# Queries, keys and values: VectorE sums and rotates each tile's queries before it takes the tile's keys and values

**Profile.** One profiled execution on the slowest core, in us unless ns is written; L12 is line 12 of the kernel. 1 busy time (PEld: TensorE's weight loads), 2 busy tenths in 40 slices (PEclk: granted clock), 3 DMA queues, 4 the chain that ended last, 5 costly groups with the idle time before them and its releaser, 6 DMA issues. The chain is left out here.

```text
span 2953.9 us, 34232 instructions
## 1 busy us (share of the span) xinstructions
PE 2664.0 (90%) x12244; PEld 2034.3 (69%) x12244; DVE 1490.2 (50%) x1840; ACT 1113.5 (38%) x1461; POOL 812.7 (28%) x685
## 2 busy tenths in 40 slices
PE   4999899999999799958999799999999989699887
PEld 3899566677668677746777455557777868677665
DVE  4196342222123578855466544433542443677775
ACT  3011443000012377752344344441332232377775
POOL 1242332212122133312100233323332312134444
PEclk7999899999999799978899899999999999799998
DMA  3110112111105487842522233332111123598985
GB/s 95 30 50 22 33 43 63 43 43 50 36 22 179 170 286 231 273 131 86 213 64 65 75 84 75 74 86 67 50 36 50 50 94 123 194 329 305 320 321 185
DMA packets 209415, 350.52 MB, mean 119 GB/s; under 512 B 40376, under 2 KB 159496, under 8 KB 189608
## 3 DMA queue, kind: packets, MB, share of 16 engines
q1 hardware_dynamic: 191824, 315.60, 32.0%
q0 software_dynamic: 17280, 33.60, 4.9%
q10 hardware_dynamic: 216, 0.07, 0.0%
HBM read 326.80 MB, written 72.48 MB: 135 GB/s over the span
## 5 line engine op out<-in xcount | busy, mean ns | idle before, releaser
L2078 DVE TENSOR_TENSOR moe_run_w_low_up<-moe_run_w,moe_run_w_high_up 128x2048 fp32r<-128x2048 f32 x116 | 265.4, 2289 | 127.7 <-ACT moe_run_w_high_up L1911 118.6
L1911 ACT CAST moe_run_w_high_up<-moe_run_w 128x2048 fp32r<-128x2048 f32 x116 | 221.2, 1906 | 114.1 <-DMA moe_run_w<-w_gate 63.9
L1848 PE MATMUL moe_run_up<-moe_run_w_high_up,moe_run_xT_high 128*128 128x512 f32 x464 | 192.6, 415 | 14.0 <-issue 13.7
L1848 PE MATMUL moe_run_up<-moe_run_w_low_up,moe_run_xT_high 128*128 128x512 f32 x464 | 184.0, 397 | 0.0
L1848 PE MATMUL moe_run_up<-moe_run_w_high_up,moe_run_xT_low 128*128 128x512 f32 x464 | 183.9, 396 | 0.0
L1394 DVE TENSOR_TENSOR merge_gated<-merge_branch,merge_gate 128x512 f32<-128x512 f32 x48 | 33.2, 691 | 280.9 <-ACT merge_gate L1378 280.7
L1257 ACT ACTIVATE mla_probs<-mla_scores 128x512 f32<-128x512 f32 x192 | 94.1, 490 | 174.6 <-PE mla_scores L1189 91.6
L1378 ACT ACTIVATE merge_gate<-merge_gates 128x512 f32<-128x512 f32 x48 | 28.7, 598 | 347.2 <-PE merge_branch L122 347.2
L1202 PE MATMUL mla_out<-mla_probs,mla_v 128*65 128x512 f32 (+3 forms) x384 | 150.4, 487 | 0.0
L134 PE MATMUL moe_run_down<-moe_run_w_high_down,moe_run_hT_high 128*128 128x512 f32 x232 | 98.3, 424 | 39.7 <-issue 36.0
L2078 DVE TENSOR_TENSOR moe_run_w_low_down<-moe_run_w,moe_run_w_high_down 128x2048 fp32r<-128x2048 f32 x58 | 132.3, 2281 | 0.0
(11 more groups left out here) (556 smaller groups left out, 7401.2 us busy)
## 6 DMA issues: line engine op xcount, KB each, us to landing
moe_run_w<-exp_w SPq DMA_DIRECT2D x72, 1024.0 KB
moe_run_w<-w_gate SPq DMA_DIRECT2D x34, 1024.0 KB
moe_run_w<-w_up SPq DMA_DIRECT2D x34, 1024.0 KB
moe_run_w<-w_down SPq DMA_DIRECT2D x34, 1024.0 KB
out_h<-x SPq DMA_DIRECT2D x16, 512.0 KB, 4.5
v<-out_v SPq DMA_DIRECT2D x16, 512.0 KB, 2.9
mla_raw_q_then_weights<-w_in SPq DMA_DIRECT2D x16, 512.0 KB, 3.9
rnn_raw<-w_in SPq DMA_DIRECT2D x16, 512.0 KB
```

The lines of the kernel that those rows point to most:

```text
L1848: last = pe.matmul(up[p][:], a, w, start=(h == 0 and k == 0), stop=(h == 1 and k == 3 * HK - 1))
L1911: act.copy(hi[p][j], raw[p][j][:]).then_inc(s_hi[j], 1)
L2078: dve.tensor_tensor(lo[p][j], raw[p][j][:], hi[p][j].bitcast(F32), ALU.subtract).then_inc(s_lo[j], 1)
```

**Timings so far.**

| what | value |
|---|---|
| median time of three runs | 2957.4 us |
| profiled execution: time, span | 2955.65 us, 2953.9 us |
| TensorE busy over the span | 2664.0 us (90%) |
| VectorE, ScalarE busy over the span | 1490.2 us (50%), 1113.5 us (38%) |
| 1543 to 1566 us (a middle tile): TensorE, VectorE, ScalarE busy of 23.00 us | 21.03, 16.11, 9.29 us, granted clock 1.00 |
| VectorE's sum of one tile's squares, median of 16 | 1.753 us |
| end of the turned heads' eviction in this stage | 1665.3 us |

**Computes.**

```python
def mla(q_c, kv_c, k_pe, pos, q_a_g, w_uq, kv_a_g, w_ukv, q_norm_g, k_norm_g):
    B, S, _ = q_c.shape
    q = (rms_norm_2(q_c, q_a_g) @ w_uq).reshape(B, S, MLA_HEADS, QK_HEAD)      # 16 heads of 96
    kv = (rms_norm_2(kv_c, kv_a_g) @ w_ukv).reshape(B, S, MLA_HEADS, QK_NOPE + V_HEAD)
    k_nope, v = kv[..., :QK_NOPE], kv[..., QK_NOPE:]
    k_pe_h = jnp.broadcast_to(k_pe[:, :, None, :], (B, S, MLA_HEADS, QK_ROPE))
    k = jnp.concatenate([k_nope, k_pe_h], axis=-1)
    q = rms_norm_2(q, q_norm_g)
    k = rms_norm_2(k, k_norm_g)
    q = jnp.concatenate([q[..., :QK_NOPE], rope(q[..., QK_NOPE:], pos)], axis=-1)
    k = jnp.concatenate([k[..., :QK_NOPE], rope(k[..., QK_NOPE:], pos)], axis=-1)
    return chunk_causal_attention(q, k, v)
```

**Modification.** VectorE's loop now has the last tile's order in all tiles: mean and rotation of the queries, then keys and values, then mean and rotation of the keys. ScalarE evicts the turned queries of the tile before, squares the queries, evicts the turned keys, and takes the root of the queries' mean ahead of the squares of the keys, in every tile. The explicit wait ahead of the squares of the queries goes, because the eviction now ahead of it waits for the same transposes. No instruction of arithmetic is added or removed.

```diff
-                    last_tile = t == NT - 1
-                    if t and not last_tile:
+                    if t:
                         copy_heads(t - 1, 0)
+                    act.wait_ge(s_q, QU * t + QU)
+                    act.activation(sq[t % 2], qk[0][t % 2], ACT.Square).then_inc(s_sq, 1)
+                    if t:
                         copy_heads(t - 1, 1)
-                    act.wait_ge(s_q, QU * t + QU)
-                    if t:
-                        act.wait_ge(s_turn, 2 * NB * (t - 1) + NB)
-                    act.activation(sq[t % 2], qk[0][t % 2], ACT.Square).then_inc(s_sq, 1)
-                    if last_tile:
-                        copy_heads(t - 1, 0)
-                        root(t, 0)
-                        copy_heads(t - 1, 1)
+                    root(t, 0)
                     act.wait_ge(s_full, t + 1)
                     act.wait_ge(s_ss, 2 * t + 1)
                     act.activation(sq[t % 2], qk[1][t % 2], ACT.Square).then_inc(s_sq, 1)
-                    if not last_tile:
-                        root(t, 0)
                     root(t, 1)
...
-                for t in range(NT - 1):
+                for t in range(NT):
+                    mean(t, 0)
+                    rotate(t, 0)
                     take_kv(t)
-                    mean(t, 0)
                     mean(t, 1)
-                    rotate(t, 0)
                     rotate(t, 1)
-                mean(NT - 1, 0)
-                rotate(NT - 1, 0)
-                take_kv(NT - 1)
-                mean(NT - 1, 1)
-                rotate(NT - 1, 1)
```

**After the run.** New time over old: 1.0081, so slower.

| | before | after |
|---|---|---|
| median of four runs each | 2960.4 us | 2984.2 us |
| profiled execution: time, span | 2955.65 us, 2953.9 us | 2984.93 us, 2983.1 us |
| this stage, from the first eviction of queries to the last of turned heads | 189.5 us | 218.3 us |

The ratio is 1.0081, with a 95% interval of 1.0061 to 1.0102: slower by 0.8%. The profiled executions lie 29.2 us apart in span, and 28.8 us of that (218.3 - 189.5) arise in this one stage. (The profiled execution of before took 2955.65 us, less than its median, so this difference is larger than that of the medians.)

The account below looks back on a forecast made before the run. TensorE was taken to bound this stage, with a new PSUM bank wait replacing the old key wait. Six periods (10 us), tile 0 (5 us) and the last tile (about 1 us) add 15 to 16 us: 2972 us, range 2963 to 2980 us.

Parts of the forecast that it names:

- The old wait goes: Middle tiles: TensorE's wait of about 2 us a tile for rotated keys goes, worth some 13 us at six or seven.
- The bank becomes the limit: Next tile's first query group waits for the bank of first keys and values; queries start 12.8 us after the eviction.
- The period of a tile: Tiles 1 to 7: period about 25.2 us against 23.55 us; six periods, 1.65 us more each, 10 us.
- The first tile: Tile 0: bank free near 1487.4 us, where TensorE now goes on near 1482.5 us; 5 us more.
- The last tile: Last tile, whose squares move behind four evictions: loses about 1 us.
- The sum: This stage: 10 us in six periods, 5 us in tile 0, about 1 us in the last; 15 to 16 us.
- The other side: Banks come free in time, only the removed key wait counts: about 2944 us; faster by over 0.3% had chance 0.07.

**Why the prediction named the right wait and too small a loss.**

The forecast was 2972 us, 14.6 us above the median then known; measured were 2984.2 us against 2960.4 us, 23.8 us more.

**Main cause.** VectorE reads the PSUM bank of a tile's first keys and values only after it has rotated the tile's queries, and TensorE needs that bank for the next tile's queries. It waits 3.4 us for it in four middle tiles, 4.5 and 4.6 us in two, and 4.9 us in the first, and behind each of these waits its clock is low for a while. With the reads moved ahead of the rotation, and all else as changed, the kernel took 2943.3 us, 0.4% less than the kernel before, which took 2956.65 us beside it. With ScalarE's new order alone, and VectorE's old one, it took 2955.5 us: that order by itself does not make the loss. It has a share in its size, though: with ScalarE squaring the queries ahead of its evictions, and VectorE's order as changed, the kernel took 2972.7 us.

**The old wait goes.** Right: the 2 us a tile that TensorE waited for rotated keys are gone from the middle tiles.

**The bank becomes the limit.** Right in mechanism and size. The bank was forecast free 12.8 us after the last query eviction, and TensorE went on after 12.55 us.

**The period of a tile.** This is the step that failed. It was put at 25.2 us, 12.8 us for the bank and 12.4 us for the three query groups, the latter taken from rows at full clock. The groups took 14.27 us in a middle tile of the changed kernel, and the period was 26.8 us at least. What was left out is that the new wait would cost clock as well as time: after idling 3.4 us TensorE fell to the lower of its two clocks, 1.2 GHz, and some eight matmuls (1.6 us over 0.2 us) followed each other at 0.43 us in place of 0.23 us (granted clock 0.94 over the tile). With the same wait filled with unused matmuls the granted clock stayed at 1.00, the period was 25.24 us, and the kernel took 2974.9 us. The Trainium skill (TensorE: Matmul & The Clock Gate, Part 1) says that a hardware monitor lets the array run at full or at half rate, by how busy it has lately been, and that idleness means half; the trace agrees, 0.43 us against 0.23 us for the same matmul.

The trace before the change held a sign of this. Of two waits of the same length there, one is followed by sixteen transposes at full clock and one by the same transposes at the lower one, and the period with the second is 25.5 us, 2 us longer than its neighbours:

```profile
1545.72 1.95 PE L2532 MATMUL qkv_turn<-all_ident,latent_squares 128*96 128x128 f32 x16 [1.97 <-DVE latent_squares L2657]
1569.28 3.61 PE L2532 MATMUL qkv_turn<-all_ident,latent_squares 128*96 128x128 f32 x16 [1.98 <-DVE latent_squares L2657]
```

**The first tile.** Forecast 5 us, measured 7.3 us. With the filled wait it was 5.2 us; the other 2.1 us are the clock again.

**The last tile.** Forecast about 1 us, measured 0.7 us.

**The sum.** With the wait filled, the stage took 14.4 us more than before, close to the forecast of 15 to 16 us. Without the filling it took another 14.4 us: 2.1 us in the first tile and 12.4 us in six periods. From the end of the wait to the last query eviction the changed kernel took 14.25 to 14.61 us in these periods, and with the wait filled it was 12.67 to 12.69 us: that is the clock, 10.1 us in the six periods and 12.2 us with the first tile. The other 2.3 us lie in two periods, where the bank came free 1.1 and 1.3 us later: there ScalarE had waited 1.03 and 1.14 us, ahead of the root, for a store to release the buffer of a turned head. So of 28.8 us, 14.4 us are what the new wait and the last tile cost beyond the old wait, 12.2 us the clock behind the new wait, and some 2.2 us the waits for stores.

**What stays open.** The profiled executions lie 28.8 us apart in this stage, the medians 23.8 us apart in all. The four runs of the kernel before spread over 9 us; its 21 later ones spread over 17.5 us and have a median of 2956.65 us, 27.6 us below the changed kernel's, which is nearer to what the stage shows. No trace of these other runs tells where they differ. Why stores held ScalarE up in two periods of the changed kernel, and in none with the wait filled, is open too.

**The other side.** Faster, by the removed wait alone, was given 2944 us. That time is what the kernel took (2943.3 us) once the reads stood ahead of the rotation: that sum was sound, but its condition, banks that come free in time, did not hold for this change.

**What to carry to other kernels.**

Before an engine's steps are reordered, list what its late steps release: here the reads that moved back were the release of a PSUM bank that TensorE, the bound engine, needed next. Put the shortest step that frees a shared buffer ahead of long private work, as the move of the reads to between mean and rotation did here (2943.3 us against 2984.2 us). And when a change gives TensorE a longer wait, price the matmuls after the wait from rows taken after a wait of that length, not from rows at full clock.

**What the runs showed of the hardware.**

How reliably the clock falls after a wait was not expected. The changed kernel's waits of 3.4 to 4.6 us, after 24 dense matmuls, were followed by slow matmuls in every period from tile 1 to 7 (granted clock 0.88 to 0.94 in each). With waits of 1.7 to 2.3 us ahead of the transposes of the keys it fell seldom: in one of six periods of the kernel before (granted clock 0.93, where the transposes after the wait took 3.61 us in place of 1.95 us), in one of six with the squares ahead of the evictions (0.93, a period of 25.7 us in place of 24.2 us), and in none of six with ScalarE's order alone (1.00). Fourteen unused matmuls of 3.20 us in all held it at 1.00. The clock can thus nearly double the price of a wait: in this stage the wait, less the one that it replaced, and the last tile cost 14.4 us, and the clock 12.2 us more.
